# Value pages of a paged cache requested by SyncE instead of GpSimd, and value products placed a step earlier

## The diff under test

SyncE requests value pages 8 to 47 and 56 to 63, between its weight loads and its stores of head rows; GpSimd requests pages 48 to 55 after the key pages, as before. Pages 16 and 17 are requested by SyncE and pages 4 to 7 by GpSimd during qkv; before, pages 12 and 13 were. Four new early buffers hold pages 4 to 7, so that the ring begins with page 8. Pages 60 to 63 are requested ahead of 56 to 59. TensorE's quads 1 to 6 stand one place or so earlier among the heads' steps, and the two waits before the last weight splits are for 40 and 44 value pages instead of 36 and 40.

```diff
@@ -216,6 +216,7 @@
                for k in range(4)]
         first4 = [at(f"pgf{k}", [P, MH, P], 28 * TILE_B + 4 * MH * P * k)[:] for k in range(3)]
         first4.append(sums[:].rearrange("p a t -> p (a t)")[:, 0:MH * P].rearrange("p (h d) -> p h d", h=MH))
+        first8 = first4 + [at(f"pgz{k}", [P, MH, P], x1 + 5472 + 4 * MH * P * k)[:] for k in range(4)]
         ring = [t[:] for t in pgw[4:]] + pgr + [t[:] for t in pgx] + [t[:] for t in pgw[:4]]
 
         L, l1 = row(0, [("Gt", [P, KT, T]), ("XR", [P, KT, 268]), ("xc", [P, KT, T]), ("thr", [P, KT, T]),
@@ -375,9 +376,11 @@
 
             if 48 <= t < 56:
                 return pg[f"pg{t - 48}"][:], s_pg[t - 48], 16 * (NB + 1)
-            if t < 4:
-                return first4[t], s_load2, 16 * 16 + 64
-            r = t - 4
+            if t < 8:
+                return first8[t], s_load2, 16 * 16 + 128
+            r = t - 8 if t < 56 else t - 4
+            if t >= 60:
+                return ring[r % 16], s_pv[2], 192
             return ring[r % 16], s_pv[r // 4 % 4], 64 * (r // 16 + 1)
 
         def query_bank(n):
@@ -467,7 +470,21 @@
                     store(conv_p[0], orow["orow"][0:3, :])
                     store(conv_s[:, 2, :], orow["orow"][3:LAST, :])
                 elif i == 1:
-                    loads(stage[i, "qkv"])
+
+                    def value_pages(first, last):
+                        for t in range(first, last):
+                            if t in (16, 17) and first < 16:
+                                continue
+                            if t >= 24:
+                                sp.wait_ge(s_vd, t - 15 if t < 56 else 48 if t < 60 else 36)
+                            buf, landed, _ = value_slot(t)
+                            pid = sp.value_load(ptab[0:1, t:t + 1], min_val=0, max_val=t_in["cache_v"].shape[1] - 1)
+                            sp.dma_start(buf, t_in["cache_v"][0][ds(pid, 1)].rearrange("o t h d -> t (o h) d")).then_inc(landed, 16)
+                    loads(stage[i, "qkv"], 0, 1)
+                    sp.wait_ge(s_load2, 16 * 16)
+                    sp.wait_ge(s_xl, 16)
+                    value_pages(16, 18)
+                    loads(stage[i, "qkv"], 1)
                     load_one(stage[1, "wo"], 0)
                     load_one(stage[1, "wo"], 1)
                     kp = t_out["k_p"][0][0].rearrange("(c t) h d -> h t c d", c=2)
@@ -475,11 +492,29 @@
                     sp.wait_ge(s_row, 3)
                     store(t_out["k_s"][0].rearrange("b s h d -> b (s h d)"), M["rowS"][32:32 + NB, :])
                     store(t_out["v_s"][0].rearrange("b s h d -> b (s h d)"), M["rowS"][64:64 + NB, :])
-                    for hh in range(MH):
+
+                    def head_rows(hh):
                         b = hh % 2
                         sp.wait_ge(s_mex, hh + 1)
                         sp.dma_start(kp[hh], mh[f"kvt{b}"][:, 0:2]).then_inc(s_kst[b], 16)
                         sp.dma_start(vp[hh], mh[f"kvt{b}"][:, 2:4]).then_inc(s_kst[b], 16)
+                    sp.wait_ge(s_mm, stage[1, "qkv"]["g0"] + 12)
+                    sp.wait_ge(s_lo, stage[1, "wo"]["g0"])
+                    value_pages(8, 24)
+                    head_rows(0)
+                    head_rows(1)
+                    value_pages(24, 28)
+                    head_rows(2)
+                    value_pages(28, 36)
+                    head_rows(3)
+                    value_pages(36, 40)
+                    head_rows(4)
+                    value_pages(40, 48)
+                    value_pages(60, 64)
+                    head_rows(5)
+                    head_rows(6)
+                    value_pages(56, 60)
+                    head_rows(7)
                     sp.wait_ge(s_vd, 60)
                     load_one(stage[1, "wo"], 2)
                     load_one(stage[1, "wo"], 3)
@@ -912,25 +947,25 @@
                 shares_T(0)
                 front(1)
                 quad(0)
+                quad(1)
                 weights_T(1)
-                quad(1)
                 front(2)
+                quad(2)
                 head_sum(1)
-                quad(2)
                 query(5)
+                quad(3)
                 weights_T(2)
-                quad(3)
+                quad(4)
                 head_sum(2)
                 front(3)
-                quad(4)
+                quad(5)
                 query(6)
                 weights_T(3)
-                quad(5)
                 head_sum(3)
                 front(4)
+                quad(6)
                 query(7)
                 weights_T(4)
-                quad(6)
                 head_sum(4)
                 front(5)
                 quad(7)
@@ -1390,7 +1425,7 @@
                 summed(0)
                 turned(6)
                 weigh(7)
-                act.wait_ge(s_vd, 36)
+                act.wait_ge(s_vd, 40)
                 split(stage[1, "qkv"], 2, 2)
                 turned(7)
                 split(stage[1, "qkv"], 2, 3)
@@ -1766,8 +1801,8 @@
                 if 48 <= t < 56:
                     pool.wait_ge(s_kd, t + 9)
                     pool.wait_ge(s_ka, t + 9)
-                elif t >= 20:
-                    pool.wait_ge(s_vd, t - 15)
+                elif t >= 24:
+                    pool.wait_ge(s_vd, t - 15 if t < 56 else 48 if t < 60 else 36)
                 buf, landed, _ = value_slot(t)
                 page(t_in["cache_v"], t, buf, landed)
 
@@ -1785,24 +1820,19 @@
                 for j in range(5, PAGES):
                     key_page(0, j)
                 pool.wait_ge(s_xl, 16)
-                for t in (12, 13):
+                for t in (4, 5, 6, 7):
                     value_page(t)
                 pool.wait_ge(s_mm, qkv["g0"] + 2)
                 value_page(3)
                 with gp.Fori(1, 3) as it:
                     for j in range(PAGES):
                         key_page(it, j)
-                pool.wait_ge(s_mm, qkv["g0"] + 12)
-                pool.wait_ge(s_lo, stage[1, "wo"]["g0"])
-                later = [t for t in range(4, NB * PAGES) if t not in (12, 13)]
                 for n in range(3, NB):
                     for j in range(PAGES):
                         key_page(n, j)
-                        if (PAGES * (n - 3) + j) % 3 < 2:
-                            value_page(later.pop(0))
                     if n == 3:
                         gp.memset(pm[:], 0.0).then_inc(s_const, 1)
-                for t in later:
+                for t in range(48, 56):
                     value_page(t)
 
             def lru():
@@ -2445,7 +2475,7 @@
                 scores(7)
                 head_out(6)
                 shares(7)
-                dve.wait_ge(s_vd, 40)
+                dve.wait_ge(s_vd, 44)
                 split(stage[1, "qkv"], 2, 2)
                 head_out(7)
                 split(stage[1, "qkv"], 2, 3)
```

## What the kernel has to compute

```
q, k, v = split(xn @ w_qkv, 3)                      # 8 heads x 128, sample row b
block_mean = page_sums.reshape(b, nb, ppb, H, HD).sum(axis=2) / MOBA_BLOCK
...
kg = gather_pages(k_pool, li, table, k_new, b_idx, lp, h_idx)
vg = gather_pages(v_pool, li, table, v_new, b_idx, lp, h_idx)
s = jnp.einsum('bqhd,bqhkld->bqhkl', qg, kg).astype(jnp.float32) * scale
s = jnp.where(mask, s, -jnp.inf).reshape(b, qb, H, n_slots * MOBA_BLOCK)
p = jax.nn.softmax(s, axis=-1).reshape(b, qb, H, n_slots, MOBA_BLOCK)
return jnp.einsum('bqhkl,bqhkld->bqhd', p, vg)      # then @ w_o
```

## The kernel as it stood

| what | value |
|---|---|
| time, median of 3 runs | 1844.99 us (1842.66 to 1853.72) |
| profiled execution: time, span | 1848.27 us, 1846.7 us |
| PE busy | 1709.5 us (93%) |
| DVE busy | 1299.1 us (70%) |
| ACT busy | 979.2 us (53%) |
| POOL busy | 554.0 us (30%) |
| mean transfer rate over the span | 211 GB/s |
| rate in slices 14, 15, 16 of 40 (600 to 738 us) | 312, 383, 412 GB/s |

### One profiled run, no edit

The page is one execution under the profiler, slowest core; times in us unless marked ns, Lnnn a source line. Parts: engine busy times, 40 slices in busy tenths (PEclk is TensorE's granted clock), DMA queues, the critical chain, the costliest instruction groups (busy, mean ns, idle before and its releaser), DMA issues.

```text
span 1846.7 us, 35291 instructions
## 1 busy us (share of the span) xinstructions
PE 1709.5 (93%) x13391; PEld 1603.3 (87%) x13391; DVE 1299.1 (70%) x2622; ACT 979.2 (53%) x1768; POOL 554.0 (30%) x548
## 2 busy tenths in 40 slices
PE   7998989999999466899999979999999988999998
PEld 7998779999998323699999979999999977999997
DVE  6987977666678786465546885554789699776565
ACT  4565646755345675255434655533445665667443
POOL 2502424541211333154112224411240133355211
PEclk9999999999999677899999989999999999999999
DMA  7767367786587899765555436555458655678750
GB/s 223 213 198 224 120 202 248 251 274 216 198 286 239 312 383 412 252 200 182 178 175 169 153 107 212 182 178 171 139 163 246 217 178 156 212 255 277 238 197 24
DMA packets 292434, 390.51 MB, mean 211 GB/s; under 512 B 9162, under 2 KB 259218, under 8 KB 292198
## 3 DMA queue, kind: packets, MB, share of 16 engines
q1 hardware_dynamic: 254884, 254.90, 43.3%
q0 software_dynamic: 37232, 133.63, 20.8%
q10 hardware_dynamic: 176, 0.09, 0.0%
HBM read 365.96 MB, written 23.22 MB: 211 GB/s over the span
## 4 chain that ended last, share of the span: by engine, by line
PE 68%; DVE 15%; ACT 6%; issue 4%; DMA 2%; DVEq 2%; POOL 2%; POOLq 1%; ACTq 0%; SPq 0%
PE G L561 21%; PE G L562 20%; PE G L563 20%; DVE wlo L1918 4%; ACT whi L1110 2%; PE A L1046 2%; PE A L520 1%; PE A L895 1%; DMA pg<-in_cache_k 1%; DVE stz L2164 1%; DVE xbc L2102 1%; DVE stx L2164 1%; DVE stz L1991 1%; ACT pg L1334 1%; DVE seg L2219 1%
## 5 line engine op out<-in xcount | busy, mean ns | idle before, releaser
L1918 DVE TENSOR_TENSOR wlo<-raw,whi 128x2048 fp32r<-128x2048 f32 x234 | 546.5, 2335 | 278.7 <-ACT whi L1110 278.5
L1110 ACT ACTIVATE whi<-raw 128x2048 fp32r<-128x2048 f32 x234 | 447.8, 1914 | 506.1 <-PE G L563 502.1
L561 PE MATMUL G<-xH,whi 128*128 128x264 f32 x2112 | 606.2, 287 | 8.6 <-DVE wlo L1918 4.8
L562 PE MATMUL G<-xH,wlo 128*128 128x264 f32 x2112 | 600.1, 284 | 0.0
L563 PE MATMUL G<-xL,whi 128*128 128x264 f32 x2112 | 599.8, 284 | 0.0
L561 PEld LDWEIGHTS G<-xH,whi 128*128 128x128 f32 x2112 | 399.6, 189 | 21.1 <-issue 7.5
L562 PEld LDWEIGHTS G<-xH,wlo 128*128 128x128 f32 x2112 | 399.8, 189 | 0.1
L563 PEld LDWEIGHTS G<-xL,whi 128*128 128x128 f32 x2112 | 397.8, 188 | 0.0
L561 PE MATMUL G<-aH,whi 128*128 128x264 f32 x1024 | 292.6, 286 | 7.4 <-DVE wlo L1918 7.4
L562 PE MATMUL G<-aH,wlo 128*128 128x264 f32 x1024 | 290.9, 284 | 0.0
L563 PE MATMUL G<-aL,whi 128*128 128x264 f32 x1024 | 290.7, 284 | 0.0
(11 more groups left out here) (485 smaller groups left out, 2912.1 us busy)
## 6 DMA issues: line engine op xcount, KB each, us to landing
raw<-in_mlp_w_up SPq DMA_DIRECT2D x64, 1024.0 KB, 5.6
raw<-in_mlp_w_down SPq DMA_DIRECT2D x64, 1024.0 KB, 5.2
raw<-in_ssd_w_in SPq DMA_DIRECT2D x48, 1024.0 KB, 5.4
pg<-in_cache_k POOLq DMA_DIRECT2D x64, 512.0 KB, 6.3
raw<-in_ssd_w_out SPq DMA_DIRECT2D x16, 1024.0 KB, 7.1
raw<-in_ple_w_gate SPq DMA_DIRECT2D x16, 1024.0 KB, 5.1
stz<-in_state_ssd POOLq DMA_DIRECT2D x28, 512.0 KB, 6.3
raw<-in_moba_w_qkv SPq DMA_DIRECT2D x12, 1024.0 KB, 7.7
```

Source lines behind the costliest of these rows:

```text
L561: mm(o, whi[u % 2][:, k, w], act_h[:, x, :], start=first, stop=False)
L562: mm(o, wlo[u % 2][:, k, w], act_h[:, x, :], start=False, stop=False)
L1110: fn(whi[u % 2][:], raw[(u + 2) % 4][:], ACT.Copy).then_inc(s_hi, 1)
L1918: V.tensor_tensor(wlo[u % 2][:], raw[(u + 2) % 4][:], whi[u % 2][:].bitcast(F32), ALU.subtract).then_inc(s_lo, 1)
```

## Measured

Run time went up by 0.59%.

| what | before | changed |
|---|---|---|
| median, 8 runs each | 1849.5 us | 1858.56 us |
| ratio to before, 95% interval | 1 | 1.0059, 1.0046 to 1.0073 |
| profiled execution: span | 1846.7 us | 1858.9 us |
| POOL busy | 554.0 us | 531.1 us |

A forecast was written before the change was run, and what follows sets the result against it. The prediction took transfers in the attention stage to run full for most of the time, yet the chain not to be transfers alone. About 3 us from key pages and 3 us at the tail sum to 6 us, 1845 to 1839, range 1831 to 1848.

The forecast's parts named there:

- They go under the qkv product, bound by TensorE, which should not notice: In the qkv product: four 512 KB value pages moved there, 2.1 MB, cost nothing because TensorE bounds that stretch.
- Value pages gone from GpSimd's sequence, so key pages 3 us sooner: Key stretch: the key pages end 3 us sooner, of at most 4.4 us that VectorE waited for them.
- the burst of value pages from SyncE: Key stretch: value pages requested on SyncE compete with key pages, so 3 us was counted instead of 4.4.
- The last value pages 3 us sooner: Tail: four of the last eight pages leave after the ninth quad, four after the twelfth; the last lands about 3 us sooner.
- the strongest way to the other side: Tail: head 5's stores behind pages 60 to 63 delay exponentials and last pages; with held-up keys, 1855 us; no separate chance.
- Products a step sooner give nothing of their own: Attention stage: value products placed a step sooner among TensorE's work bring no gain of their own.
- Four pages leave the full stretch, worth 5.1 us: Attention stage after qkv: four 512 KB pages leave where transfers run full, 2.1 MB, or 5.1 us at 414 GB/s.

## Review

### Why the prediction was wrong

The forecast was 1839 us, 6 us faster than 1845; the kernel became slower, 1858.56 us against 1849.5 (ratio 1.0059, 1.0046 to 1.0073).

The main cause is SyncE's order of work. The change put value pages into the one sequence that also issues weight loads and stores, and two transfers that other engines wait for came to stand behind them: the fifth qkv weight chunk (4.9 us) and the k and v rows of head 5 (about 6 us). With two of SyncE's pages put behind the weight chunks, head 5's stores put ahead of four pages, and four of GpSimd's pages requested later (below, the three moves), and nothing else altered, the kernel went from 1.0059 to 1.0001 of the time before.

- **"They go under the qkv product, bound by TensorE, which should not notice": this step failed.** TensorE noticed, by 4.9 us between layer 0's last residual and the end of qkv (78.7 to 83.7 us). The fifth weight chunk was requested at 533.92 us instead of 523.85, behind a wait for the normalised input and two pages, and with two more pages in GpSimd's sequence; it took 16.99 us and ScalarE, which had found it ready at 545.99, got it at 550.93. About 3 us of the loss is TensorE standing still (2.08 us busy from 550 to 555), the rest matmuls at the lower clock just after (0.66 granted from 555 to 560, the levels being 1.2 and 2.4 GHz). It took SyncE's wait, SyncE's two pages and GpSimd's four together: with SyncE's two pages moved behind the chunks the stretch was 78.7 us, with GpSimd's four pages moved later 78.7 us, with the chunk issued ahead of the wait 78.8 us. A busy TensorE says that it is fed, not how much slack its next load has; that slack was read from no row.
- **Value pages gone from GpSimd's sequence, so key pages 3 us sooner: failed.** The last key page was scored 106.7 us behind the end of qkv instead of 105.6. GpSimd's sequence largely left the chain, yet the stretch got no shorter. In the changed kernel landings of key pages took its place there (37.1% of the stretch, 14.5% before), in the kernel with the three moves VectorE's scoring (33.2%, 9.9% before). The median landing of a key page rose from 6.3 to 7.5 us, and VectorE's waits for them from 4.4 to 5.9 us, beside the burst of value pages from SyncE that the prediction had set against this gain. VectorE's own work took about 88 us of this stretch in every kernel traced, and none ran it under 105.6 us. Why three of the reordered kernels ran it in 108 us is not settled.
- **The last value pages 3 us sooner: failed, by the mechanism that the prediction named as the strongest way to the other side and left outside its range.** SyncE stored head 5's rows only after pages 60 to 63, at 739.08 us; head 7's exponentials moved from 8.3 to 16.6 us behind the first product of the second half, TensorE stood still 9.42 us, and the last page landed at 764.86 instead of 754.17 us. With the stores put ahead of those four pages the tail, from the last key page to the output product, fell from 55.6 to 49.0 us (49.7 before the change). The sentence that named it gave 1855 us, 10 us more than 1845, close to what came. That nearness is in part luck: its terms were the stores and held-up keys, and 4.9 us of the measured loss lay in qkv, which it left out.
- **Products a step sooner give nothing of their own:** nothing in the traces contradicts this, but no run had them alone.
- **Four pages leave the full stretch, worth 5.1 us (a size named beside the sum): failed.** The bytes did not leave it. From the end of qkv to the last key page the kernel before moved 39.2 MB, the changed one 39.8, and the one with the three moves 39.6, at 371 to 373 GB/s. In the changed kernel 40 value pages were requested in it instead of 33, so later pages were drawn forward into the room. What became lighter is the stretch behind the last key page (share 1.01 before, 0.85 with the three moves), and there the time fell by only 1.1 us, 49.7 to 48.6: with the three moves head 5's store, 14.84 us to land behind eight pages, still stands on the chain ahead of head 7's exponentials. The kernel with the three moves is at 1.0001 (0.999 to 1.0011) of the time before. What fewer bytes in the key stretch would be worth, no run shows.

The Trainium skill, "DMA: Bandwidth & Descriptors", section "Issuing engines are not separate DMA queues", says that transfers issued by several engines interleave on the same DMA engines, so that issuing from another engine saves only the time of its sequencer. The runs agree: GpSimd's busy time fell from 554.0 to 531.1 us, and the kernel with the three moves gained nothing.

The Trainium skill, "DMA: Bandwidth & Descriptors", section "Queues, rings and completion order", says that descriptors of one queue are consumed in ring order on each DMA engine. The store fits this: with head 5's stores issued right behind eight value pages, its v rows took 15.85 us to land, where no store of a head's rows took over 10.8 us before the change; in the changed kernel, right behind four pages, they took 9.00 us, which alone shows nothing, as it lies within the 5.3 to 10.8 us of before.

### What to carry to other kernels

Before bulk loads move into another engine's sequence, list what that sequence already issues and who waits for it: a store whose completion frees a buffer, or the next weight chunk, belongs ahead of pages that are needed later. A wait put into such a sequence delays everything behind it, so the request times of the old transfers should be compared first. Bytes that are moved ahead of a full stretch do not leave it less full when the same change lets other transfers be requested earlier: count what each stretch moves before and after. Here the key stretch moved 39.2 MB and then 39.8.

### What the runs showed of the hardware

The issue of a transfer on SyncE can itself stall. A weight chunk's issue takes 0.37 us at the median, but one took 9.39 us in the changed kernel while transfers were full (1.04 share from 540 to 550), where before the change the longest of the same twelve took 1.24 us. A value page's issue took 0.36 us at the median and 6.14 us at most (into the buffers `pgw`), and a store of v rows up to 4.60 us, where before none took over 0.47 us. The rows of the chunk loads in the changed kernel (ns min/median/max, first and last start us):

```profile
L434 SPq DMA_DIRECT2D raw<-in_moba_w_qkv x12: 367/373/9389, 492.9 to 577.3; - x12
```

So a run of requests on SyncE delayed what followed twice here: in the transfer, and in the time until it was issued. How much must be outstanding for that, no run shows.
